# A hybrid decoder layer on eight cores: engine programs without blocks, one transpose group per DeltaNet round, and a third value tile in the last head

## The diff under test

**Programs.** The blocks are gone: `@on(nc.tensor)` appends each stage's program to its engine's stream, without barriers, branches or semaphore clears. Some semaphores are shared between stages and some new waits stand where a barrier stood; DC, `turns` and `freq` are allocated outside the stages, and the third attention bank is now a half of DC.

**Rounds.** `pd` is laid out so that chunk pair i of half 0 and of half 1 lie side by side; one 128 x 128 transpose turns both. A round has one group of four transposes that waits for both `pT_copied`; half 0 lands in partitions 0 to 63 and half 1 in 64 to 127 of one bank of DC. The small products behind the rounds (`ZZ`) move to a free half of DA for j = 1, with a wait on the chain's `v_copied`.

**Dealing out.** `CUTS` has one piece less in share 2 (after k k^T) and one more in share 10 (round 2, second place, empty before). The last head has its own list: `EARLY` holds 24 halves, for three tiles; `EARLY_CUTS` deals them to the shares. The third tile goes to the upper bank of DC. Unit V+2 is split right behind V+1; V+3 where it was; units V+4 and V+5 after rounds 3 and 4. `V_STEPS` has 28 steps.

```diff
+def on(engine):
+    return lambda program: program(engine)
-def natural_unit(k, pe, u, out, xh, xl, m0, first, last, stationary):
+def natural_unit(k, pe, u, out, xh, xl, m0, first, last, stationary, parts=(0, 1)):
-    for i in range(2):
+    for i in parts:
 # in every stage, for every engine:
-        with nc.Block() as block:
-            @block.tensor
+        @on(nc.tensor)
-EARLY_TILES = 2
+EARLY_TILES = 3
+EARLY = ([(m, t, i) for m in range(2) for t in range(2) for i in range(2)]
+         + [(2, 0, 0), (2, 0, 1), (2, 1, 0), (2, 1, 1)] + [(m, 2, i) for m in range(3) for i in range(2)]
+         + [(3, t, i) for t in range(3) for i in range(2)])
+EARLY_CUTS = (0, 2, 4, 6, 8, 10, 11, 13, 14, 16, 17, 18, 19, 20, 21, 22, 23, 24, 24)
+LATE_SPLITS = (3, 4)
-        CUTS = (0, 4, 6, 13, 19, 25, 26, 27, 28, 29, 30, 30, 31, 32, 35, 36, 37, 38, PIECES)
+        CUTS = (0, 4, 6, 12, 18, 24, 25, 26, 27, 28, 29, 30, 31, 32, 35, 36, 37, 38, PIECES)
+        def early(pe, i0, i1):
+            for m, t, i in EARLY[i0:i1]:
+                pe.wait_ge(k.w_split, V_UNITS + m + 1)
...
+                last = natural_unit(k, pe, V_UNITS + m, bank(t) if t < 2 else DC[:, HALF:2 * HALF], k.xh, k.xl, 2 * m,
+                                    m == 0, m == KT // 2 - 1, lambda x, mm: value_tile(x, mm, 0, t), parts=(i,))
 # pe_step, rounds 0 to 4:
-                for j in range(2):
-                    pe.wait_ge(s.pT_copied, 10 * g + 2 * r + j + 1)
+                pe.wait_ge(s.pT_copied, 10 * g + 2 * r + 2)
...
-                        last = pe.transpose(ch(DC, c)[0:CHUNK, :], pd[:, c, 0, :], k.ident[:, :])
+                    last = pe.transpose(ch(DC, i), pd[:, 0, i, :, :].rearrange("p j n -> p (j n)"), k.ident[:, :])
                     last.then_inc(s.p_turned, 1)
-                    pe_link(k, pe, chain_bank, g - 1, slot(r, 2 + j))
-                    if j == 0:
+                pe_link(k, pe, chain_bank, g - 1, slot(r, 2))
                         share()
+                pe_link(k, pe, chain_bank, g - 1, slot(r, 3))
 # spread_p, for ACT (j = 0) and DVE (j = 1):
-            turned = tiles(DC[0:CHUNK, j * HALF:(j + 1) * HALF])
+            turned = tiles(DC[BLOCKS[j], 0:HALF])
 # act_step, before an_rows, before the rounds, and in them (dve_step alike, with rest_unit):
+            if h == HEADS:
+                round_unit(k, act, V_UNITS + 2)
...
-                for u in range(V_UNITS + 2, V_UNITS + SPLIT_SLOTS):
-                    split_round(act, u, True)
+                round_unit(k, act, V_UNITS + 3)
...
+                if h == HEADS and r in LATE_SPLITS:
+                    round_unit(k, act, V_UNITS + SPLIT_SLOTS + LATE_SPLITS.index(r))
 # waits in place of the joints: DeltaNet's PE, attention's PE, ACT, DVE, POOL
+            pe.wait_ge(k.set_up.copied, k.set_up.V_COPIED)
+            pe.wait_ge(k.set_up.gam_read, 2)
+            pe.wait_ge(k.chain.t_done, 2 * HEADS)
+            pe.wait_ge(k.dn.d_copied, 2 * HEADS)
+            pe.wait_ge(k.chain.o_copied, HEADS - 1)
+                if (g, i, t) == (1, 1, 0):
+                    act.wait_ge(k.chain.t_done, 2 * HEADS)
+                    act.wait_ge(k.chain.qd_done, HEADS)
-                        dve.wait_ge(pos_loaded, 32)
+                    dve.wait_ge(pos_loaded, 16 + 32)
+                    dve.wait_ge(k.chain.o_done, HEADS - 1)
+            pool.wait_ge(k.chain.o_done, HEADS - 1)
```

More of the change, by code:

```diff
@@ new lines, in _, with half_frame @@
+        @on(nc.tensor)
+        def _(pe):
+            def half_frame(f):
+                return lambda x, m: x[:, m, f * HALF:(f + 1) * HALF]
+            for m in range(KT):
+                pe.wait_ge(x_split, m + 1)
+                for u, banks in ((0, DB_BANKS), (1, K_BANKS)):
+                    pe.wait_ge(k.w_split, u + 1)
+                    for f in range(2):
+                        last = turned_unit(k, pe, u, ps[banks[f]][:, :], k.xh, k.xl, half_frame(f), m, m + 1)
+                    if m == KT - 1:
+                        last.then_inc(k.w_used, 1)
+            pe.wait_ge(k.w_split, 3)
+            turned_unit(k, pe, 2, ps[V_BANKS[0]][:, :], k.xh, k.xl, half_frame(0), 0, KT // 2)
+            pe.wait_ge(copied, DB_COPIED)
+            pe.wait_ge(const, CONSTS)
+            for t in range(TT):
+                last = pe.transpose(ps[2][:, t * 16:(t + 1) * 16], dbT[:, t * P:(t + 1) * P], k.ident[0:16, 0:16])
+            last.then_inc(db_turned, 1)
+            turned_unit(k, pe, 2, ps[V_BANKS[0]][:, :], k.xh, k.xl, half_frame(0), KT // 2)
+            turned_unit(k, pe, 2, ps[V_BANKS[1]][:, :], k.xh, k.xl, half_frame(1)).then_inc(k.w_used, 1)
+            pe.wait_ge(decay_step, G_READY)
+            pe.matmul(ps[4][:, 0:64], upto[:, :], g[:, :], start=True, stop=True)
+            pe.matmul(ps[5][:, 0:64], ones[:, :], g[:, :], start=True, stop=True).then_inc(gam_done, 1)
@@ L764, in share @@
                 i = next(cut)
-                pieces(pe, h, CUTS[i], CUTS[i + 1])
+                if h == HEADS:
+                    early(pe, EARLY_CUTS[i], EARLY_CUTS[i + 1])
+                else:
+                    pieces(pe, h, CUTS[i], CUTS[i + 1])
             share()
@@ L1102, in dve_step @@
             dve.wait_ge(s.p0T_done, g + 1)
-            dve.tensor_tensor(half(pd, 1), half(pd, 0), rep(k.ident_2[:, :], TT), ALU.add).then_inc(s.dt_init, 1)
+            p0, d0 = (pd[:, a, :, :, :].rearrange("p i j n -> p (i j) n") for a in range(2))
+            dve.tensor_tensor(d0, p0, rep(k.ident_2[:, :], TT), ALU.add).then_inc(s.dt_init, 1)
             dve.wait_ge(s.x2_exp, g + 1)
@@ L1108, in dve_step @@
             if h == HEADS:
[L1109 to L1110 removed]
+                rest_unit(k, dve, V_UNITS + 3)
             for r in range(6):
@@ new lines, in _ @@
+        def _(sync):
+            load_units(k, sync, 5, 3 * HEADS + 1 + RAW_SLOTS)
+        @on(nc.tensor)
+        def _(pe):
+            pe.sem_inc(s.half_done, 2)
+            pe.wait_ge(k.set_up.copied, k.set_up.V_COPIED)
+            pieces(pe, 0, 4 * KT, PIECES)
+            pe.wait_ge(k.set_up.gam_read, 2)
+            for g in range(HEADS):
+                pe_step(pe, g)
+        @on(nc.scalar)
+        def _(act):
+            for q in proj_read:
+                act.sem_inc(q, 2)
+            act.activation(k.kT[0][:, :], k.kT[0][:, :], ACT.Silu).then_inc(s.silu_done, 1)
+            copy_proj(act, 0, Q, 0)
+            silu(act, 0, Q)
+            for g in range(HEADS):
+                act_step(act, g)
@@ new lines, in _ @@
+        @on(nc.vector)
+        def _(dve):
+            conv(dve, 0, Q)
+            conv(dve, 0, V)
+            for g in range(HEADS):
+                dve_step(dve, g)
+        @on(nc.gpsimd)
+        def _(pool):
+            pool.wait_ge(k.set_up.x_split, KT)
+            for b in range(2):
+                pool.memset(qd[b][:, :, :], 0.0).then_inc(s.qd_zero, 1)
+            pool.wait_ge(k.set_up.gam_done, 1)
+            for t in (p_full, no):
+                pool.memset(t[:, :, :], 0.0).then_inc(s.zeros, 1)
+            for g in range(HEADS):
+                pool_step(pool, g)
```

1707 lines of the change are left out of this document (813 added, 894 removed).

## The program it belongs to

```python
def unit_lower_inverse(n):          # (I - n)^-1 of a strictly lower 64x64 block
    t, p = eye + n, n
    for _ in range(int(math.log2(C)) - 1):      # 5 times
        p = p @ p
        t = t + t @ p
    return t
...
t = unit_lower_inverse(n)
u, w = t @ (v * beta), t @ (k * beta * exp(gam))
def step(state, xs):                # one chunk after the other
    v_new = u_n - w_n @ state
    o_n = q_dec @ state + qk @ v_new
    state = g_tot * state + k_dec^T @ v_new
```

## The kernel as it stood

| | us |
|---|---|
| median of 3 runs (lowest, highest) | 961.46 (960.51, 961.52) |
| the profiled execution: its time | 958.81 |
| the profiled execution: span of the slowest core, number 6 | 956.5 |
| spans of the eight cores | 946.2 to 956.5 |
| setup, to the first barrier | 0 to 46.5 |
| DeltaNet, heads 0 to 6, then head 7 | 48.6 to 461.7, to 523.0 |
| attention: values, then queries and keys | 523.0 to 577, to 658.9 |
| own part | 658.9 to 956.5 |

### One profiled run, no edit

How to read it: one execution, slowest core, us unless ns; L and a number is a source line. 1 busy time by engine, 2 the same in 40 slices (tenths; PEclk the granted TensorE clock), 3 DMA queues, 4 the chain that set the end, 5 groups by cost and what they waited for, 6 DMA issues and landing times. The chain is left out here.

```text
span 956.5 us, 16607 instructions; the slowest of 8 cores (946.2 to 956.5 us)
## 1 busy us (share of the span) xinstructions
PE 886.8 (93%) x5232; PEld 749.0 (78%) x5232; DVE 627.2 (66%) x976; ACT 507.8 (53%) x910; POOL 62.8 (7%) x68
## 2 busy tenths in 40 slices
PE   5999999999999999999788999998799799979996
PEld 4787888888888888888677789986577598758874
DVE  5465665846658466574753845775795785588987
ACT  5255444545455544455443345655676666656774
POOL 0020010200102011020200000001120000000000
PEclk9999999999999999999999999999999899989999
DMA  8040001000010000100000635544876999289993
GB/s 266 36 133 23 23 23 46 23 24 23 24 45 23 24 26 21 46 23 23 2 1 23 198 111 167 185 156 146 255 222 203 310 317 330 87 246 329 336 333 126
DMA packets 34115, 118.50 MB, mean 124 GB/s; under 512 B 4208, under 2 KB 5616, under 8 KB 34032
## 3 DMA queue, kind: packets, MB, share of 16 engines
q1 hardware_dynamic: 33024, 113.78, 36.1%
q0 software_dynamic: 1008, 3.67, 1.9%
HBM read 116.91 MB, written 0.52 MB: 123 GB/s over the span
## 5 line engine op out<-in xcount | busy, mean ns | idle before, releaser
L219 DVE TENSOR_TENSOR wlo<-raw,whi 128x1024 fp32r<-128x1024 f32 x115 | 144.4, 1279 | 61.0 <-ACT whi L214 58.7
L214 ACT ACTIVATE whi<-raw 128x1024 fp32r<-128x1024 f32 x115 | 118.6, 1053 | 29.2 <-DMA raw<-in_weights 18.3
L224 PE MATMUL PP<-xh,whi 128*128 128x512 f32 (+2 forms) x320 | 125.1, 391 | 2.1 <-ACTq L1178 2.1
L226 PE MATMUL PP<-xh,wlo 128*128 128x512 f32 (+2 forms) x320 | 115.7, 361 | 0.0
L225 PE MATMUL PP<-xl,whi 128*128 128x512 f32 (+2 forms) x320 | 115.3, 360 | 0.0
L245 PE MATMUL PP<-whi,xh 128*128 128x512 f32 x166 | 69.1, 416 | 11.1 <-DVE wlo L219 7.6
L226 PEld LDWEIGHTS PP<-xh,wlo 128*128 128x128 f32 x320 | 60.2, 188 | 9.8
L224 PEld LDWEIGHTS PP<-xh,whi 128*128 128x128 f32 x320 | 60.6, 189 | 8.9 <-issue 2.2
L247 PE MATMUL PP<-whi,xl 128*128 128x512 f32 x166 | 66.0, 398 | 0.0
L246 PE MATMUL PP<-wlo,xh 128*128 128x512 f32 x166 | 66.0, 398 | 0.0
L225 PEld LDWEIGHTS PP<-xl,whi 128*128 128x128 f32 x320 | 60.7, 190 | 6.2
(11 more groups left out here) (399 smaller groups left out, 2079.1 us busy)
## 6 DMA issues: line engine op xcount, KB each, us to landing
raw<-in_weights SPq DMA_DIRECT2D x153, 512.0 KB, 5.3
pr<-in_weights SPq DMA_DIRECT2D x20, 512.0 KB, 11.0
oa<-in_weights SPq DMA_DIRECT2D x10, 512.0 KB, 10.0
qT<-in_weights SPq DMA_DIRECT2D x10, 512.0 KB, 11.2
ga<-in_weights SPq DMA_DIRECT2D x10, 512.0 KB, 9.7
xn<-in_x_frame SPq DMA_DIRECT2D x8, 512.0 KB, 11.5
turned_p<-in_ln_g POOLq DMA_DIRECT2D x3, 512.0 KB, 5.9
turned_p<-in_ln_b POOLq DMA_DIRECT2D x3, 512.0 KB, 10.1
```

The lines of the kernel that those rows point to most:

```text
L214: act.activation(split_part(k, u, 0), tiles(k.raw[raw_slot(u)]), ACT.Copy).then_inc(k.w_rounded, 1)
L219: dve.tensor_tensor(split_part(k, u, 1), tiles(k.raw[raw_slot(u)]), split_part(k, u, 0).bitcast(F32), ALU.subtract).then_inc(k.w_split, 1)
L224: pe.matmul(out, w_hi, x_hi, start=first, stop=False)
L226: return pe.matmul(out, w_lo, x_hi, start=False, stop=last)
```

## A guess before measuring

PE was taken to bound the first seven heads. Gains of 1.1 + 12.0 + 5.7 + 1.9 = 20.7 us took the profiled 958.81 to 938.1, or 940.8 on the median's scale; range 933 to 950.

## Measured

New time over old: 0.9754, so faster.

The kernel after takes 937.26 us (median of 4 runs, 936.03 to 938.9) beside 960.99 for the kernel before: a ratio of 0.9754, with a 95% interval from 0.9735 to 0.9773. That is 23.7 us less. The forecast was 940.8 in 933 to 950, so the sign, the size and the range held; four of its terms did not (the joint at 48 us, head 0, the rounds of the last head, the values), and two of these cancelled each other.

The account below looks back on a forecast made before the run.

Parts of the forecast that it names:

- Joint 1: DeltaNet's start at 48.62 us: PE would wait only for ACT's last copy into `xpad`, starting at 47.5; gain 1.1 us.
- Rounds of heads 1 to 6: DeltaNet rounds: each head loses 2.15 us of PE work, less 0.48 of new idle; gain 1.67 a head, 10.0 together.
- rival one: DeltaNet rounds are bound by copies: seven heads give 3.5 us in place of 12.0, total 949.3 us; chance 0.11.
- rival two: More gain: all 2.15 us of each head and 4.5 us at Joint 3, total 935.1 us; chance 0.08.
- Head 0: First DeltaNet head: no links and nothing of the v kind to wait for, so it gains 2.0 us.
- The shared bank: ACT and DVE spread from one bank of DC at once, in different partitions; price taken as zero.
- rival four: The shared bank serializes the two spreads, about 0.7 us in each of 40 rounds: 968.8 us, slower; chance 0.08.
- The last head's wait: Share 2 of the last head: PE stands from 468.5 to 476.2 for V+1's split; first round 1.8 us later.
- I put their length equal to before, less the two halves: Last head's rounds: 14 halves in place of six, late splits included, length unchanged except 1.4 us less behind the last products.
- Values: Value stretch: four steps gone, 5.6 us packed plus 0.5 for waits, gain 6.1 us (5.6 to 7.7).
- Rival three: Last head: new wait, slower clock and two late splits use up what the third tile saves, 946.5 us; chance 0.07.
- Joint 3: Attention scores at 659 us: x's split is made while PE works on keys; gain 1.9 us (0.3 to 4.5).

Follow-up runs that it names:

- Experiment 5: Kernel after with share 2 of the last head empty, ACT's release ahead of its exponent and two pieces moved into v-copy waits: 0.966 of the kernel before.
- experiment 3: Two runs that separate the merged transposes from the moved piece, 3a and 3b: 0.997 and 0.985 of the kernel before.
- 3a: Kernel before with only the merged transposes (new `pd`, one group per round, `ZZ`), old list of pieces and joints: 0.997 of the kernel before.
- 3b: Kernel after with the old `CUTS`, so the 0.70 us piece stays in share 2: 0.985 of the kernel before.
- experiment 2: Kernel after without the late splits of units V+4 and V+5, which the value stretch makes itself: 0.982 of the kernel before.
- experiment 4: Kernel after with two early tiles in place of three (16 halves, no late splits, 32 value steps): 0.981 of the kernel before.

## Afterwards

### Why the prediction held, and where not

- **Joint 1** was put at 1.1; PE's idle fell by 0.67, and PE's first matmul came 0.3 earlier on core 6 and 0.6 by the medians of the cores. The step "What it needs there is the last piece of ACT's copy" missed a second condition, the release by ACT's queue, which stands behind one more exponent. Experiment 5 put the release first and the copy became the last condition; from its end to PE's start it was still 0.36 (48.02 + 0.46 to 48.84 on core 1), where the forecast put 0.1 for the signal.
- **Rounds of heads 1 to 6**: 10.0 forecast, 9.93 measured; round of kind v 2.25 against 2.24, moved piece 0.70 a head by experiment 3. The seven heads together gave 10.7 of the forecast 12.0, so rival one (3.5) and rival two (15.05) fall.
- **Head 0**: 2.0 forecast, 0.80 measured. The step "nothing of the v kind to wait for" is true, but the head has another wait: without links there is too little to do between the transposes and the next round, and PE waits for ACT's spread, in five rounds (before, 1.2 us in two):

```profile
PE DA L857 <- ACT dn_p_full L1049: 2.1, 4, 0.5
...
PE DA L860 <- ACT dn_p_full L1049: 0.9, 1, 0.9
```

  The merge gave this head 0.4 us at the most (53.75 in 3a and 54.14 in 3b, 54.18 before); most of its 0.80 is the moved piece.

- **The shared bank**: the price of zero held, and rival four (968.8) falls by the round shown above. By the Trainium skill ("PSUM — Partial Sum Buffer", section "PSUM bank collisions raise a hardware error") two engines may access one bank at the same time as long as they are in different quadrants (groups of 32 partitions); the trace agrees, with 0.77 and 0.87 us side by side and 0.77 and 0.85 apart.
- **The last head's wait** was placed right (7.75 of idle, 7.7 forecast) and the delay of the decay rows nearly: 468.86 is 6.66 behind the last mark at 462.20, and the forecast's 479.2 was 6.1 behind 473.10; the first round came 2.37 later instead of 1.8, since the decay rows themselves ran at the lower clock (1.92). The step that failed is "I put their length equal to before, less the two halves": 38.07 from the first round to the first value step, and not 34.1. Up to the last small products the rounds took 31.8 before and 36.9 after, 5.1 more. The eight halves of the third tile are 1.9 of it (33.9 in experiment 2 against 32.0 in experiment 4) and the two late splits 1.3 (experiment 2), both of which the forecast put at nothing; the second fall of the clock is 1.6 (36.9 on core 6 against 35.2 on cores 0 and 4), and 0.3 is open. A stretch of the rounds by over 3 us is one of the prediction's own signs of being wrong, and it came, also without the second fall. Behind the rounds the two halves are gone, as forecast, and PE's wait ahead of the values fell from 1.93 to 0.99; the forecast's own figure of 1.2 for that wait did not go into its sum.
- **Values**: 6.1 forecast, 9.4 without the 0.3 of the scores' idle. By experiment 4 the four steps are worth 6.9 and not 5.6: steps with a link come 1.62 apart, not 1.4. The other 2.5 are in the steps that stayed, where the term of 0.5 for waits was mis-sized. PE's idle in values and keys went from 3.1 to 0.8; the first four steps of before, each with a new unit or a link to wait for, took 2.0 us each; after, they take 1.62, with the late splits or without (experiment 2).
- Last head and values missed by 4.5 and by 3.3, in opposite directions; their sum, 4.8 on core 6 with the scores' idle, is near the forecast's 5.7 + 0.3 by this cancelling, which is luck. Rival three is half true: the new wait, the fill and the clock made the last head 4.9 longer, but the values gave more than that.
- **The sum** is in part luck too. Without the own part's end the stretches of core 6 gave 17.8, where the forecast has 20.7; the own part, put at zero, gave 3.7, and so the total came to 21.5.
- **Joint 3**: 1.9 forecast (its two terms, 0.32 + 1.45, make 1.77), 2.09 measured and 0.3 of idle ahead of the scores.
- The own part's last microseconds (3.7 on core 6, 1.7 by the medians) were not forecast; no run separates them from the scatter of the cores, and they stay open.

### What to carry to other kernels

When work is dealt into waits, look up what the filler itself waits for: two halves in front of a critical transpose cost more (4.3 to 5.4 us) than the third tile brought (3.8), and moving them by one place gave back about 6 us. Instructions taken from a packed engine are worth their time only in the places where no chain of copies ends later; the timetable of one real round told the places. The piece moved by the change was worth its whole length, the two that experiment 5 moved into the waits that were left two thirds of theirs. Work put beside a chain of copies isn't free either: the late splits and the third tile's halves made the last head's rounds 3.2 us longer. A barrier that is replaced by semaphores leaves the next condition in line, so read what else the first instruction behind it waits for, queue by queue.

### What the runs showed of the hardware

- PE's clock fell to its lower level after idles of 7.75, 3.04, 3.03 and 2.76 us, and in the kernel after a second time in the first round, after 7.6 us in which PE was busy 5.41 with no idle over 1.4: the same stretch takes 36.4 us on two cores of an execution and 38.0 to 39.5 on the six others, in one program with the same data sizes. In head 0 of core 5 it fell with no idle over 0.85 us ahead of it, and cost 5 us (404.4 against 399.3 to 399.8 on the other cores). Here a stretch with holes cost more than its holes, and not on every core alike.
- A subtract of a split takes DVE 1.22 us alone. The one that PE waited for in the last head started at 463.15, while POOL's product ran from 462.20 to 464.10, and took 2.03 us, to 465.18: 1.08 behind the end of POOL's product. PE went on at 465.32. In the kernel before the subtract beside POOL's product took 2.03 as well. The Trainium skill ("SBUF — State Buffer", section "🔬 SBUF: two separate sides") tells of a port pair that a DVE instruction with two SBUF inputs and a GpSimd instruction that reads SBUF hold exclusively, one after the other; the trace agrees with it here to about 0.15 us (1.08 behind POOL's end, 1.22 alone).
